# Dense products in token spans of 240 and 280, with the high weights streaming both parts of the first 240 tokens at once

### What does this kernel compute?

```python
def rmsnorm(x, g):
    xf = x.astype(jnp.float32)
    return xf * lax.rsqrt(jnp.mean(xf * xf, axis=-1, keepdims=True) + EPS) * g

def swiglu(h, w_gu, w_down):
    gu = h @ w_gu
    return (jax.nn.silu(gu[..., :FF]) * gu[..., FF:]) @ w_down
...
    cols = h @ p['w_in']
...
    q = rmsnorm((h @ w_xq).reshape(b, t, X_HEADS, X_HEAD), xq_norm)
...
    return o @ w_xo
```

### What does the change do?

The token spans of all dense products but the memory's become 240 and 280. High and low parts of an activation lie in one tensor, low part first. In the span of 240 one matmul with the high weights streams the high and the low activations, 480 columns into 480 columns of one PSUM bank, and one with the low weights and the high activations adds 240 columns onto the second half, the one of high x high; the span of 280 keeps three matmuls. So one output tile has two partial sums for its first 240 tokens, and they are added when the tile is read: VectorE adds the second one in before the old operation. Where the tile is scaled, the first partial sum is copied out of PSUM ahead of that, by VectorE, or in the gate and up products by ScalarE.

```diff
+CUT = 240
...
+class Parts:
+    def __init__(self, t, kt):
+        self.t, self.kt = t, kt
+    def __getitem__(self, part):
+        return self.t[:, 1 - part, 0:self.kt]
+    def both(self, k, a, b):
+        return self.t[:, :, k, a:b]
...
-                passes = ((hi, leg.x[0]), (hi, leg.x[1]), (lo, leg.x[0]))
-                for n, (w, v) in enumerate(passes):
-                    first, last = u % per == 0 and k == 0 and n == 0, u % per == per - 1 and k == kt - 1 and n == 2
-                    for s, (a, b) in enumerate(leg.spans):
-                        if isinstance(i, int) and (u, k, s) in begun:
-                            continue
-                        ins = nc.tensor.matmul(self.ps[:, 2 * (o % 2) + s, 0:b - a], w[:, k, :], v[:, x, a:b],
-                                               start=first, stop=last)
+                first, last = u % per == 0 and k == 0, u % per == per - 1 and k == kt - 1
+                for s in range(len(leg.spans)):
+                    if isinstance(i, int) and (u, k, s) in begun:
+                        continue
+                    ins = self.passes(leg, 2 * (o % 2), s, x, hi[:, k], lo[:, k], first, last)
...
+    def passes(self, leg, bank, s, x, hi, lo, first, last):
+        nc, (a, b) = self.nc, leg.spans[s]
+        high, low = leg.x[0][:, x, a:b], leg.x[1][:, x, a:b]
+        if b - a == CUT:
+            two = self.ps[:, bank, 512 - 2 * CUT:512].rearrange("p (x n) -> p x n", x=2)
+            nc.tensor.matmul(two, hi, leg.x.both(x, a, b), start=first, stop=False)
+            return nc.tensor.matmul(two[:, 1], lo, high, start=False, stop=last)
+        out = self.ps[:, bank + s, 0:b - a]
+        nc.tensor.matmul(out, lo, high, start=first, stop=False)
+        nc.tensor.matmul(out, hi, high, start=False, stop=False)
+        return nc.tensor.matmul(out, hi, low, start=False, stop=last)
...
+    def tile_out(self, bank):
+        return self.banks(bank, 2)[:, 512 - CUT:512 - CUT + N]
+    def tile_low(self, bank):
+        return self.ps[:, bank, 512 - 2 * CUT:512 - CUT]
...
-    def scaled_tile(self, dve, leg, norm, o, out):
+    def scaled_tile(self, dve, leg, norm, o, out, low_at=None):
         self.tile_done(dve, leg, o)
         if o == 0:
             dve.wait_ge(self.scale_ready.sem, norm.scale + 1)
-        self.nc.vector.tensor_tensor(out, self.pair(2 * (o % 2)), self.rstd[:].rearrange("p (s n) -> p s n", s=2),
-                                     ALU.mult).then_inc(self.product_read[o % 2].sem, 1)
+        bank = 2 * (o % 2)
+        first, low = self.tile_out(bank)[:, 0:CUT], out[:, 0:CUT]
+        if low_at is None:
+            self.dve.step(self.nc.vector.tensor_copy(low, self.tile_low(bank)))
+        else:
+            dve.wait_ge(self.low_kept.sem, low_at)
+        self.dve.step(self.nc.vector.tensor_tensor(first, first, low, ALU.add))
+        self.nc.vector.tensor_tensor(out, self.tile_out(bank), self.rstd[:], ALU.mult).then_inc(self.product_read[o % 2].sem, 1)
     def added_tile(self, dve, leg, o):
         self.tile_done(dve, leg, o)
-        x = self.tile_pair(self.x, o)
-        self.nc.vector.tensor_tensor(x, x, self.pair(2 * (o % 2)), ALU.add).then_inc(self.product_read[o % 2].sem, 1)
+        x, bank = self.x[:, o], 2 * (o % 2)
+        self.dve.step(self.nc.vector.tensor_tensor(x[:, 0:CUT], x[:, 0:CUT], self.tile_low(bank), ALU.add))
+        self.nc.vector.tensor_tensor(x, x, self.tile_out(bank), ALU.add).then_inc(self.product_read[o % 2].sem, 1)
     SPANS = [(0, HALF), (HALF, N)]
+    DENSE = [(0, CUT), (CUT, N)]
...
+                def low_tile(n, out):
+                    self.tile_done(act, legs[1], n)
+                    nc.scalar.activation(out[:, 0:CUT], self.tile_low(2 * (n % 2)), ACT.Copy).then_inc(self.low_kept.sem, 1)
                 for t in range(FT):
+                    gate = self.gate[t % 2]
+                    low_tile(2 * t, gate)
                     self.tile_read(act, legs[1], 2 * t)
-                    gate = self.gate[t % 2]
                     nc.scalar.activation(gate, gate, ACT.Silu).then_inc(self.silu_done.sem, 1)
+                    low_tile(2 * t + 1, self.up)
```

More of the change, by code:

```diff
@@ L358, in __init__ @@
         at = MAP["o"]
-        self.src = [self.place("src_hi", MAP["c"] + 12 * N, [KT, N], F32R), self.place("src_lo", at, [KT, N], F32R)]
-        self.hid = [self.place(f"hid_{p}", at + i * FT * N, [FT, N], F32R) for i, p in enumerate(("hi", "lo"))]
-        self.mx = [self.place(f"mx_{p}", at + 2 * FT * N + i * KT * N, [KT, N], F32R) for i, p in enumerate(("hi", "lo"))]
+        self.src = Parts(self.place("src", at, [2, 20, N], F32R), KT)
+        self.hid = Parts(self.place("hid", at, [2, FT, N], F32R), FT)
+        self.mx = Parts(self.place("mx", at + 2 * FT * N, [2, KT, N], F32R), KT)
         at = MAP["c"] + 24 * N
-        self.mem_x = [self.place(f"mem_{p}", at + i * KT * MEM, [KT, MEM], F32R) for i, p in enumerate(("hi", "lo"))]
+        self.mem_x = Parts(self.place("mem", at, [2, KT, MEM], F32R), KT)
         self.mem_sq = self.place("mem_sq", at, [KT, MEM], F32)
@@ L377, in __init__ @@
         self.unit_done = self.new_counter("unit_done")
+        self.low_kept = self.new_counter("low_kept")
         self.product_read = [self.new_counter(f"product_read{i}") for i in range(2)]
@@ L622, in begin @@
             hi, lo = (t[:, (leg.at + u) % 2, 0:kt * P].rearrange("p (k n) -> p k n", k=kt) for t in self.w2)
[L623 to L626, removed]
+            self.passes(leg, 2 * (u % 2), s, k, hi[:, k], lo[:, k], k == 0, k == kt - 1)
     def tile_done(self, eng, leg, o):
@@ L712, in start @@
                 self.take(read, 1)
-            leg = self.leg(self.lin["in0"], self.mx, self.SPANS)
+            leg = self.leg(self.lin["in0"], self.mx, self.DENSE)
             @block.sync
@@ L791, in projected @@
                 self.split(dve, leg.at + o + 2)
-            self.scaled_tile(dve, leg, norm, o, self.tile_pair(self.c, o if order is None else order[o]))
+            self.scaled_tile(dve, leg, norm, o, self.c[:, o if order is None else order[o]])
             if o in beside:
@@ L820, in out_memory_query @@
         with self.stage() as block:
-            legs = self.out_leg, self.leg(xkv, self.mem_x, [(0, MEM)]), self.leg(xq, self.mx, self.SPANS)
+            legs = self.out_leg, self.leg(xkv, self.mem_x, [(0, MEM)]), self.leg(xq, self.mx, self.DENSE)
             @block.sync
@@ L1021, in _ @@
                         self.split(dve, legs[2].at + o + 2)
-                    self.scaled_tile(dve, legs[2], norm, o, self.tile_pair(q, o))
+                    self.scaled_tile(dve, legs[2], norm, o, q[:, o])
                     if o == 2:
@@ L1048, in feed_forward @@
         silus, ready, his, los = (self.take(s, FT) for s in (self.silu_done, self.hidden_ready, self.hidden_hi, self.hidden_lo))
+        lows = self.take(self.low_kept, 2 * FT)
         with self.stage() as block:
-            legs = [self.xo_leg, self.leg(gu, self.mx, self.SPANS),
-                    self.leg(down, self.hid, self.SPANS, 2)]
+            legs = [self.xo_leg, self.leg(gu, self.mx, self.DENSE),
+                    self.leg(down, self.hid, self.DENSE, 2)]
             if not last:
@@ L1054, in feed_forward @@
                 next_gain, next_norm = self.param("g_mix"), Norm(self)
-                legs.append(self.leg(self.lin["in1"], self.mx, self.SPANS))
-            def stacked(t):
-                return t[:].rearrange("p (s n) -> p s n", s=2)
+                legs.append(self.leg(self.lin["in1"], self.mx, self.DENSE))
             @block.sync
@@ L1133, in _ @@
                     self.split(dve, g + 2)
-                    self.scaled_tile(dve, legs[1], norm, 2 * t, stacked(self.gate[t % 2]))
-                    self.scaled_tile(dve, legs[1], norm, 2 * t + 1, stacked(self.up))
+                    self.scaled_tile(dve, legs[1], norm, 2 * t, self.gate[t % 2], lows + 2 * t + 1)
+                    self.scaled_tile(dve, legs[1], norm, 2 * t + 1, self.up, lows + 2 * t + 2)
                     self.tile_read(dve, legs[1], 2 * t + 1)
@@ L2229, in rwkv_output @@
             his, done = self.take(self.source_hi, KT), self.take(self.source_ready, 4)
-            self.out_leg = self.leg(following, self.src, self.SPANS)
+            self.out_leg = self.leg(following, self.src, self.DENSE)
             @block.sync
@@ L2368, in attention @@
             his = self.take(self.source_hi, HP + 1)
-            self.xo_leg = self.leg(following, self.src, self.SPANS)
+            self.xo_leg = self.leg(following, self.src, self.DENSE)
             @block.sync
```

### Where does the old version spend its time?

How to read it: one execution, slowest core, us unless ns; L and a number is a source line. 1 busy time by engine, 2 the same in 40 slices (tenths; PEclk the granted TensorE clock), 3 DMA queues, 4 the chain that set the end, 5 groups by cost and what they waited for, 6 DMA issues and landing times. The chain is left out here.

```text
span 2099.7 us, 40063 instructions
## 1 busy us (share of the span) xinstructions
PE 1979.3 (94%) x17677; PEld 1851.2 (88%) x17677; DVE 1195.2 (57%) x1469; ACT 505.3 (24%) x845; POOL 236.9 (11%) x222
## 2 busy tenths in 40 slices
PE   7999889989899999999999988888898899999999
PEld 6999669879859999999999975577897599999999
DVE  6885574568446555554457447455864365555432
ACT  2222544242232111110022035343322221111000
POOL 3110122022102000000110011112311020000000
PEclk9999889999999999999999999899899999999999
DMA  5222220024362222232222233302345422222321
GB/s 195 81 79 84 81 94 4 2 93 163 133 257 98 93 85 96 90 107 93 81 75 93 86 113 95 125 15 72 146 170 196 194 84 99 89 91 90 111 97 55
DMA packets 55284, 215.44 MB, mean 103 GB/s; under 512 B 6771, under 2 KB 9459, under 8 KB 48627
## 3 DMA queue, kind: packets, MB, share of 16 engines
q1 hardware_dynamic: 55154, 213.59, 28.6%
HBM read 198.07 MB, written 15.50 MB: 102 GB/s over the span
## 5 line engine op out<-in xcount | busy, mean ns | idle before, releaser
L594 PE MATMUL ps<-mx_hi,w_hi 128*128 128x260 f32 x2560 | 521.8, 285 | 17.5 <-DVE w_lo L567 9.6
L594 PE MATMUL ps<-mx_hi,w_lo 128*128 128x260 f32 x2560 | 517.5, 284 | 0.0
L594 PE MATMUL ps<-mx_lo,w_hi 128*128 128x260 f32 x2560 | 516.6, 283 | 0.0
L594 PEld LDWEIGHTS ps<-mx_hi,w_hi 128*128 128x128 f32 x2560 | 397.1, 189 | 21.8 <-DVE w_lo L567 9.8
L594 PEld LDWEIGHTS ps<-mx_hi,w_lo 128*128 128x128 f32 x2560 | 396.5, 189 | 0.0
L594 PEld LDWEIGHTS ps<-mx_lo,w_hi 128*128 128x128 f32 x2560 | 395.6, 189 | 0.0
L565 DVE CAST w_hi<-w 128x1024 fp32r<-128x1024 f32 (+1 forms) x240 | 180.7, 753 | 287.4 <-PE ps L594 287.1
L567 DVE TENSOR_TENSOR w_lo<-w,w_hi 128x1024 fp32r<-128x1024 f32 (+1 forms) x240 | 315.2, 1313 | 8.3
L594 PE MATMUL ps<-hid_hi,w_hi 128*128 128x260 f32 x704 | 141.8, 283 | 0.0
L594 PE MATMUL ps<-hid_hi,w_lo 128*128 128x260 f32 x704 | 141.7, 283 | 0.0
L594 PE MATMUL ps<-hid_lo,w_hi 128*128 128x260 f32 x704 | 141.3, 282 | 0.0
(11 more groups left out here) (519 smaller groups left out, 2783.3 us busy)
## 6 DMA issues: line engine op xcount, KB each, us to landing
w<-in_w_gu SPq DMA_DIRECT2D x88, 512.0 KB, 3.2
w<-in_w_in SPq DMA_DIRECT2D x56, 512.0 KB, 3.2
w<-in_w_down SPq DMA_DIRECT2D x32, 704.0 KB, 4.0
w<-in_w_xkv SPq DMA_DIRECT2D x32, 512.0 KB, 3.3
scr<-in_mem_k SPq DMA_DIRECT2D x10, 1024.0 KB, 6.9
scr<-in_mem_v SPq DMA_DIRECT2D x10, 1024.0 KB, 14.9
w<-in_w_out SPq DMA_DIRECT2D x16, 512.0 KB, 7.0
w<-in_w_xq SPq DMA_DIRECT2D x16, 512.0 KB, 3.3
```

The lines of the kernel that those rows point to most:

```text
L594: ins = nc.tensor.matmul(self.ps[:, 2 * (o % 2) + s, 0:b - a], w[:, k, :], v[:, x, a:b], start=first, stop=last)
```

### What were the times without the change?

| what | before |
|---|---|
| median of the runs | 2098.3 us |
| span of the profiled execution | 2099.7 us |
| TensorE matmul busy | 1979.3 us (94%) |
| weight loads busy (beside the matmuls) | 1851.2 us (88%) |
| VectorE busy | 1195.2 us (57%) |
| ScalarE busy | 505.3 us (24%) |
| 260-column dense matmuls (line 594) | 3 x (2560 + 704 + 464) = 11184 |
| mean record of one of them | 283 to 287 ns |
| readout of a 520-column tile on VectorE (lines 692, 700) | 696 ns |
| granted TensorE clock, 640 to 930 us (gate and up, first layer) | 1.00 |

### What did the forecast say?

TensorE itself was taken as the limit in the dense products, 1408.5 of 2099 us. From 2098 us, 20 us saved on matmuls and about 5 us back for VectorE gave 2083 us, range 2058 to 2102.

### Did it help?

The edit cost 0.51% of the run time.

The changed kernel took 2111.9 us (median of 6 runs, 2110.53 to 2118.07), the kernel before 2101.61 us beside it (2097.37 to 2107.91). The ratio is 1.0051, with a 95% interval of 1.0033 to 1.0068: slower by half a per cent, where 2083 us was forecast.

What follows compares the result with a forecast made beforehand.

Steps and rivals of the forecast that it cites:

- The term of TensorE: Dense products: one matmul and one weight load of six go, saving 11 ns per step, 1864 steps, 20 us, all on the path.
- VectorE's cost: New additions and copies on VectorE show at stage ends and a little in the first projection: about 5 us back.
- each about half of 0.70 us: Each tile's new addition or copy of 240 columns on VectorE takes about half of a 520-column product's 0.70 us.
- a copy in every tile outside gate and up: Outside gate and up, each tile gains a VectorE copy besides the addition of 240 columns.
- the new work fits in gate, up and down: There VectorE waited 3.10 us before the product and 1.96 us before the next split, so 0.4 to 0.8 us more fits.
- a little in the first projection: First projection, where VectorE is busier: its new work shows a little, within the about 5 us back.
- The joints: Where a stage ends on VectorE (leg joints, last tile), the new work shows, some ten times 0.4 us.
- The rival that was named: Lone 240-column matmul below one column per cycle: about 100 ns more per step, 186 us, about 2270 us; slower overall 0.20.

### Why was the prediction wrong?

**Main cause.** The change put 114 us of copies and additions onto VectorE (its busy time went from 1195 to 1317 us) for a saving of about 7 us on TensorE. With VectorE's copies and additions of the first partial sum left out, and all the rest of the change in place, the kernel took 2094.07 us, 0.9966 of the kernel before; with them it took 2111.9 us, 1.0051. So they cost some 18 us, more than twice what the shorter stream gives. About 12 of them fell on the first projection, by an estimate: with that one product put back to two spans of 260 the kernel took 2100.7 us, 11.2 us less, and that gave up some 0.9 us of TensorE's saving (216 steps of 4.0 ns).

**The term of TensorE was almost three times too large.** The prediction took 11 ns off each of 1864 steps, 20 us in all, because 260 columns at one column per cycle of 2.4 GHz need 108.3 ns and the matmuls came every 120.0 ns, and it read the difference as a fixed cost of each instruction. Most of it goes with the columns: in the changed kernel the granted clock is still 1.00, and 240 columns took 110 ns, 280 took 129 and 480 took 217 (medians of the distance to the next matmul), about 0.46 ns per column at every length. The step got 4.0 ns shorter (gate and up of one layer 254.46 to 253.05 us over 352 steps). The prediction's own pair of measurements held the warning: from 256 to 260 columns the distance grew from 117.1 to 120.0 ns, 0.7 ns per column and not 0.42, and it was not fitted.

Two things make up the 4.0 ns. With the matmul of 480 columns split into two of 240 the step took 727.1 ns, so the merged instruction does save 8.2 ns; but the uneven spans, which the prediction priced at nothing, take 4.2 ns back, since six matmuls of 260 took 722.9 ns. With spans of 256 and 264 six matmuls took 721.5 ns, the merge saved 4.1 ns of that, and the kernel took 2113.44 us.

The Trainium skill's page "TensorE: Matmul & The Clock Gate", section "Back-to-back issue gap", gives the gap of an isolated matmul at the full clock as columns divided by 2.4 plus 2.5 ns. A small fixed part agrees with the trace, where a line through 110 ns for 240 and 217 ns for 480 columns leaves 3 ns; the level does not hold for this stream: by that formula 480 columns would take 202.5 ns, an estimate from that page, where the trace has 217.

**VectorE's cost was put at 5 us and was some 18.** The prediction's "each about half of 0.70 us" was low: an operation on 240 columns took 0.40 to 0.42 us, where 520 columns take 0.70. It also counted a copy in every tile outside gate and up, and the residual tiles have none. That the new work fits in gate, up and down was right: in gate and up VectorE still waits 3.10 us, and down took 126.29 us in place of 126.70. What failed is the step "a little in the first projection", about 1 us of the 5. That product went from 188.42 to 194.95 us between its first and last dense matmul, and with it alone put back the kernel took 2100.7 us, 1.0002 of the kernel before. A round there is two output tiles and one level of other work beside them; VectorE's two idle times in it came to 0.38 + 1.67 = 2.05 us, and the copies and additions need 1.75 us: by this sum alone they would have fitted.

**What broke the sum is a stall.** The prediction counted VectorE's free time and not what GpSimd does at the time. Before the change, the wait for TensorE put VectorE's second cast of a round (the making of a weight unit's high part) 1.92 us behind the start of GpSimd's product of 2.42 us (125.45 against 123.53 us). The additions use that wait up, and the cast meets the product just begun, at 128.44 us. The cast begins at 128.73 and ends at 131.40, 0.5 us after GpSimd; it takes 2.67 us, against 1.04 us in the kernel before, and 0.69 us undisturbed. So 1.75 + 1.63 us are added and only 2.05 us were free; 1.3 us are left over in each round (13.69 to 15.03 us), and TensorE waits for them six times, 7.8 us in all. With GpSimd's product cut to 32 of 512 columns from its third level on, and all copies and additions in place, the cast took 0.69 us, the round 13.63 us, the projection 189.47 us and the kernel 2106.72 us, 5 us less than with the whole product.

The Trainium skill says on its page "SBUF — State Buffer", section "SBUF: two separate sides", that VectorE and GpSimd share a pair of ports as an exclusive lock, and that a VectorE operation in a two-port mode waits for the whole of a GpSimd instruction that began first. The trace agrees in time: the cast that began 0.29 us after GpSimd's product ended only after it. In which mode the cast ran no trace here shows.

**The joints** between the products, priced at some 4 us, cost about 6 by the same estimate, the rest of the 18. The two memory products took 25.6 us each in place of 23.7: their tiles last only 2.8 us, and the additions in the residual tiles ahead of them delay a weight split; without VectorE's copies and additions they took 23.75. With these gone, a wait of TensorE at the attention's start, 6.6 us in the two layers together, fell to 4.8 us, as in the kernel before.

**The rival that was named** as the way to a slower kernel, 240 columns at half pace or less, with 2270 us, did not happen: 110 ns. The kernel became slower by VectorE's work, which the sum had priced at a quarter of its size.

**What is not settled.** The profiled executions differ by 9 us and 12 us where medians differ by 10 and 18; single legs also carry a dip of the granted clock in some executions (mean 0.66 from 31 to 36 us before the change and 1.00 after it, about 1.7 us in the first projection), so the loss of the first projection is 6.5 to 8.2 us. The execution with GpSimd's product cut small had that dip too, so the stall is worth 5.5 to 7.2 us of the projection; why the kernel gained only 5 us by it, and 11 us by putting the projection back, stays open. What the 0.46 ns per column come from stays open too, as does why spans of 240 and 280 are slower than nearly even ones and why the merge saves 8.2 ns at 240 and 4.1 ns at 256 columns.

### What carries over to other kernels?

A distance between matmuls is split into a part per column and a part per instruction only with two lengths that lie far apart; the difference to the ideal pace at one length says nothing of which it is. A readout that grows by 0.9 us per tile is priced stage by stage, as the period of the stage's round on that engine against the period of the bottleneck, and not by its mean busy share. When VectorE's order shifts, look at what GpSimd runs at the new time of each cast or copy: here the cast grew by 1.63 us per round, and with that undone the additions fitted into the round (13.63 us).

### What did the runs show of the hardware that was not expected?

- The reduced-precision float32 matmuls took about 0.46 ns per column at a granted clock of 1.00, from 240 to 480 columns (110, 129 and 217 ns for 240, 280 and 480).
- Steps of equal columns and equal count of matmuls differ with the spans: six of 260 took 722.9 ns, three of 256 and three of 264 took 721.5, three of 240 and three of 280 took 727.1. Merging two of the six saved 4.1 ns at 256 and 8.2 ns at 240.
- A VectorE cast of 1024 columns took 0.69 us alone and 2.67 us when it began 0.29 us into a GpSimd product of 2.42 us; the subtraction of the same size, begun after it, took its usual 1.23 us.
